# Stick-breaking sums as rounded pairs with alternating score heads, and gates and branch products computed token by token with 512 columns moving

**Profile.** One profiled execution on the slowest core, in us unless ns is written; L12 is line 12 of the kernel. 1 busy time (PEld: TensorE's weight loads), 2 busy tenths in 40 slices (PEclk: granted clock), 3 DMA queues, 4 the chain that ended last, 5 costly groups with the idle time before them and its releaser, 6 DMA issues.

```text
span 2165.3 us, 40750 instructions
## 1 busy us (share of the span) xinstructions
PE 2153.0 (99%) x13860; PEld 1943.4 (90%) x13860; DVE 1545.7 (71%) x2760; ACT 1195.5 (55%) x1972; POOL 706.6 (33%) x342
## 2 busy tenths in 40 slices
PE   8999999999999999999999999999999999999999
PEld 6789989999999988888877899899999999888887
DVE  5767868977777766666567678699777786666665
ACT  5755555477777533333367544454777885333332
POOL 1400006887777500000023000178777774000000
PEclk9999999999999999999999999999999999999999
DMA  6444554555555555555654445545555555555554
GB/s 229 149 145 144 176 187 144 185 175 165 164 160 161 175 194 193 194 193 194 195 191 154 147 147 186 171 150 184 174 158 164 164 159 178 194 192 193 193 193 155
DMA packets 103763, 377.25 MB, mean 174 GB/s; under 512 B 11760, under 2 KB 11760, under 8 KB 103152
## 3 DMA queue, kind: packets, MB, share of 16 engines
q1 hardware_dynamic: 102528, 371.24, 53.8%
q10 hardware_dynamic: 1136, 4.79, 0.6%
HBM read 374.94 MB, written 1.05 MB: 174 GB/s over the span
## 4 chain that ended last, share of the span: by engine, by line
PE 98%; DVE 1%; ACT 0%; DMA 0%; issue 0%; SPq 0%; ACTq 0%; DVEq 0%
PE ps L501 29%; PE ps L502 29%; PE ps L503 29%; PE ps L838 3%; PE ps L509 3%; PE ps L520 1%; PE ps L511 1%; PE ps L644 1%; PE ps L799 1%; PE ps L617 0%; PE ps L605 0%; PE ps L716 0%; DMA raw<-in_stream 0%; PE ps L709 0%; DVE hT L1269 0%; PE ps L632 0%
## 5 line engine op out<-in xcount | busy, mean ns | idle before, releaser
L1121 ACT ACTIVATE w_hi<-raw 128x1024 fp32r<-128x1024 f32 x512 | 523.5, 1054 | 438.3 <-PE ps L503 437.9
L486 POOL TENSOR_TENSOR w_lo<-raw,w_hi 128x1024 fp32r<-128x1024 f32 x264 | 634.0, 2416 | 268.9 <-ACT w_hi L1121 268.9
L501 PE MATMUL ps<-hT,w_hi 128*128 128x256 f32 x2432 | 692.4, 285 | 0.0
L502 PE MATMUL ps<-hT,w_hi 128*128 128x256 f32 x2432 | 688.1, 283 | 0.0
L503 PE MATMUL ps<-hT,w_lo 128*128 128x256 f32 x2432 | 688.0, 283 | 0.0
L501 PEld LDWEIGHTS ps<-hT,w_hi 128*128 128x128 f32 x2432 | 466.7, 192 | 2.1 <-issue 2.1
L502 PEld LDWEIGHTS ps<-hT,w_hi 128*128 128x128 f32 x2432 | 466.7, 192 | 0.1
L503 PEld LDWEIGHTS ps<-hT,w_lo 128*128 128x128 f32 x2432 | 466.5, 192 | 0.0
L501 PE MATMUL ps<-w_hi,wgt_hi 128*128 128x512 f32 x1024 | 398.5, 389 | 0.0
L503 PE MATMUL ps<-w_hi,wgt_lo 128*128 128x512 f32 x1024 | 398.4, 389 | 0.0
L502 PE MATMUL ps<-w_lo,wgt_hi 128*128 128x512 f32 x1024 | 398.4, 389 | 0.0
(11 more groups left out here) (194 smaller groups left out, 2834.5 us busy)
## 6 DMA issues: line engine op xcount, KB each, us to landing
raw<-in_w_u SPq DMA_DIRECT2D x256, 512.0 KB, 3.5
raw<-in_w_v SPq DMA_DIRECT2D x256, 512.0 KB, 3.7
raw<-in_stream SPq DMA_DIRECT2D x192, 512.0 KB, 3.6
arena<-in_bias ACTq DMA_DIRECT2D x2, 1024.0 KB, 6.2
arena<-in_subk ACTq DMA_DIRECT2D x2, 1024.0 KB, 6.1
x<-in_x SPq DMA_DIRECT2D x4, 256.0 KB, 4.9
out<-x SPq DMA_DIRECT2D x4, 256.0 KB, 2.1
arena<-in_params ACTq DMA_DIRECT2D x2, 283.5 KB, 3.4
```

Of the source, the lines that this page charges most:

```text
L486: nc.gpsimd.tensor_tensor(w_lo[:, i, :], raw[:, i, :], w_hi[:, i, :].bitcast(F), ALU.subtract).then_inc(early_ready.sem, 1)
L501: mm(out_, left[0], right[0], start=start, stop=False, skip_group_check=group)
L502: mm(out_, left[0], right[1], start=False, stop=False, skip_group_check=group)
L1121: f(w_hi[:, slot, :], raw[:, slot, :], ACT.Copy).then_inc(hi_ready.sem, 1)
```

**Old kernel.**

| | us |
|---|---|
| median of 3 runs | 2166.24 (2165.2 to 2167.34) |
| the profiled execution, its own time | 2167.15 |
| its span | 2165.3 |
| TensorE busy | 2153.0 (99%) |
| VectorE busy | 1545.7 (71%) |
| ScalarE busy | 1195.5 (55%) |
| GpSimd busy | 706.6 (33%) |
| TensorE's share of the chain that ended last | 98% |

**Task.**

```python
proj = h @ w_in[layer]
(aq, ak, av, bq, bk, bv, cq, ck, cv, gl) = jnp.split(proj, SPLIT_POINTS, axis=-1)   # gl: 3 * 1024 wide
...
z = jnp.einsum('bhqd,bhkd->bhqk', qblk, k).astype(jnp.float32) * scale
log_keep = jnp.where(strict, jax.nn.log_sigmoid(-z), 0.0)
later = lax.cumsum(log_keep, axis=3, reverse=True) - log_keep
a = jnp.where(strict, jnp.exp(jax.nn.log_sigmoid(z) + later), 0.0)
...
up = jnp.einsum('bsnw,nwd->bsnd', branches, w_branch[layer])
gates = jax.nn.sigmoid(gl.reshape(B, S, N_BRANCH, D).astype(jnp.float32)).astype(up.dtype)
merged = jnp.sum(gates * up, axis=2)
x = x + merged @ w_out[layer]
h2 = rms_norm(x, norm2_g[layer])
x = x + peer(h2, peer_wq[layer], peer_subkeys[layer], peer_u[layer], peer_v[layer])
```

**Patch.** It touches four things. The logarithms of the stick-breaking branch are rounded by ScalarE (`round_keep`) and the rest is taken by VectorE (`rest_keep`), so each sum is two fp32r products in place of one of plain fp32; the pieces after it move to later slots. The score products of that branch for two heads that lie on different halves of the rows are issued in turn. The gates and the branch products have 128 tokens as the stationary side and move 512 columns of weights; the gates use one bank for each token tile, are scaled by a per-token factor (VectorE takes tile 0, ScalarE tile 1), and the broadcast product `spread(0)` of that factor is dropped. The merged sum is then by token, so sixteen 128x128 transposes a layer and their split follow (`merged_transposes`, `split_merged`).

```diff
+        _, keep_hi, keep_lo = overlay(("at_gate", [P, GATE], F), ("keep_hi", [P, 6, 512], FR), ("keep_lo", [P, 6, 512], FR))
+        _, sums_r = overlay(("at_mrg", [P, MRG + 512], F), ("sums_r", [P, 2, P], FR))
...
-                def by_feature(bank, n0, signal, parts=(0, 1)):
-
-                    for c2 in parts:
-                        pe.wait_ge(w_ready.sem, w_ready.at(layer, n0 + c2 + 1))
-                        for kc in range(KC):
-                            last = product(ps[:, bank, c2 * T:(c2 + 1) * T],
-                                           [w[:, (n0 + c2) % SLOTS, kc * P:(kc + 1) * P] for w in (w_hi, w_lo)],
-                                           [h[:, kc, :] for h in (hT_hi, hT_lo)], start=(kc == 0), stop=(kc == KC - 1))
-                        last.then_inc((w_used if c2 == 0 else signal).sem, 1)
-
...
+                    pe.wait_ge(side_ev.sem, side_ev.at(layer, max(4, c + 2)))
+                    kt, _, heads = c_heads(c)
+                    n = (2 - kt) * P
+                    for j in range(len(heads)):
+                        for d in range(2):
+                            h = c_heads(c + d)[2][j]
+                            rows = slice(64 * d, 64 * d + 64)
+                            last = mm(ps[:, 4 + (c + d) % 4, j * n:(j + 1) * n],
+                                      qkT[rows, 5, h // 2, kt * P:(kt + 1) * P], qkT[rows, 4, h // 2, kt * P:T],
+                                      start=True, stop=True)
+                            if j == len(heads) - 1:
+                                last.then_inc(side_mm.sem, 1)
+
+                def c_later(c):
+
                     kt, par_, heads = c_heads(c)
-                    pe.wait_ge(side_ev.sem, side_ev.at(layer, max(4, c + 1)))
-                    n = (2 - kt) * P
-                    for j, h in enumerate(heads):
-                        rows = slice(64 * par_, 64 * par_ + 64)
-                        last = mm(ps[:, 4 + c % 4, j * n:(j + 1) * n],
-                                  qkT[rows, 5, h // 2, kt * P:(kt + 1) * P], qkT[rows, 4, h // 2, kt * P:T],
-                                  start=True, stop=True)
-                    last.then_inc(side_mm.sem, 1)
-
-                def c_later(c):
-
-                    kt, par_, heads = c_heads(c)
-                    pe.wait_ge(masks_ready.sem, masks_ready.at(layer, 1))
-                    pe.wait_ge(keep_ready.sem, keep_ready.at(layer, 1 if c < 3 else 2))
+                    pe.wait_ge(keep_split.sem, keep_split.at(layer, 1 if c < 3 else 2))
                     if c >= 2:
                         pe.wait_ge(loga_ready.sem, loga_ready.at(layer, c - 1))
-                    last = mm(ps[:, 6 + c % 2, :], from_here, ce[:, c, :], start=True, stop=(kt == 1))
+                    mm(ps[:, 6 + c % 2, :], sums_r[:, 0, :], keep_hi[:, c, :], start=True, stop=False)
+                    last = mm(ps[:, 6 + c % 2, :], sums_r[:, 0, :], keep_lo[:, c, :], start=False, stop=(kt == 1))
                     if kt == 0:
                         g = (c - 2) // 2
-                        last = mm(ps[:, 6 + c % 2, :].rearrange("p (h q) -> p h q", h=2)[:, :, P:T], ones,
-                                  ce[:, par_, 2 * g * P:(2 * g + 2) * P].rearrange("p (h q) -> p h q", h=2),
-                                  start=False, stop=True)
+                        for part, keep_ in enumerate((keep_hi, keep_lo)):
+                            last = mm(ps[:, 6 + c % 2, :].rearrange("p (h q) -> p h q", h=2)[:, :, P:T], sums_r[:, 1, :],
+                                      keep_[:, par_, 2 * g * P:(2 * g + 2) * P].rearrange("p (h q) -> p h q", h=2),
+                                      start=False, stop=(part == 1))
                     last.then_inc(later_mm.sem, 1)
...
                     5: ((c_transposes, 4),), 8: ((c_transposes, 5),),
-                    10: ((c_scores, 0), (c_scores, 1)), 11: ((c_scores, 2), (c_scores, 3)),
-                    12: ((c_scores, 4),), 13: ((c_scores, 5),),
-                    17: ((ab_transposes, 0),), 21: ((c_later, 0),), 22: ((c_later, 1), (ab_transposes, 1)),
-                    23: ((c_later, 2),), 24: ((c_later, 3),),
-                    25: ((c_later, 4), (ab_transposes, 2)), 26: ((c_later, 5),),
-                    29: ((ab_transposes, 3),), 31: ((c_out, 0), (c_out, 1)),
+                    10: ((c_scores, 0),), 11: ((c_scores, 2),), 13: ((c_scores, 4),),
+                    17: ((ab_transposes, 0),), 23: ((c_later, 0), (ab_transposes, 1)),
+                    24: ((c_later, 1),), 25: ((c_later, 2),), 26: ((c_later, 3), (ab_transposes, 2)),
+                    27: ((c_later, 4),), 28: ((c_later, 5),),
+                    29: ((ab_transposes, 3),), 33: ((c_out, 0), (c_out, 1)),
                     32: ((first_score, 0),), 34: ((first_score, 1),),
...
                 def gate_slot(n):
 
-                    g, c2 = n // 2, n % 2
-                    if g < 2:
+                    cb, k = n // 4, n % 4
+                    slot = N_QKV + n
+                    if n == 0:
                         pe.wait_ge(yc_ready.sem, yc_ready.at(layer, 2))
-                    elif c2 == 0:
-                        pe.wait_ge(gate_ev.sem, gate_ev.at(layer, g - 1))
-                    by_feature(6 + g % 2, N_QKV + 2 * g, gate_mm, (c2,))
+                    pe.wait_ge(w_ready.sem, w_ready.at(layer, slot + 1))
+                    for t in range(TT):
+                        if k == 0 and cb:
+                            pe.wait_ge(gate_ev[t].sem, gate_ev[t].at(layer, cb))
+                        for kc in range(2):
+                            last = product(ps[:, 6 + t, :],
+                                           [a[:, 2 * k + kc, t * P:(t + 1) * P] for a in (hT_hi, hT_lo)],
+                                           [w[:, slot % SLOTS, kc * 512:(kc + 1) * 512] for w in (w_hi, w_lo)],
+                                           start=(k == 0 and kc == 0), stop=(k == 3 and kc == 1))
+                        if k == 3:
+                            last.then_inc(gate_mm.sem, 1)
+                    if k < 3:
+                        last.then_inc(w_used.sem, 1)
...
+                def merged_transposes(n):
+
+                    t, half = n % 2, n // 2
+                    pe.wait_ge(merged_whole.sem, merged_whole.at(layer, n + 1))
+                    transposes(ps[:, (6, 7, 0, 1)[n], :], merged[:, t, half * 512:(half + 1) * 512], 4
+                               ).then_inc(mergedT_mm.sem, 1)
+
                 for u in range(12):
                     n = N_QKV + N_GATE + u
-                    if u < 2:
-                        pe.wait_ge(yb_ready.sem, yb_ready.at(layer, u + 1))
+                    g, k = u // 2, u % 2
                     if u % 4 == 0:
                         pe.wait_ge(y_split.sem, y_split.at(layer, u // 4 + 1))
-                    if u >= 4:
-                        pe.wait_ge(up_taken.sem, up_taken.at(layer, u - 3))
                     pe.wait_ge(w_ready.sem, w_ready.at(layer, n + 1))
-                    for c2 in range(2):
-                        for wc in range(4):
-                            at = wc * 256 + c2 * P
-                            last = product(ps[:, u % 4, c2 * T:(c2 + 1) * T],
-                                           [w[:, n % SLOTS, at:at + P] for w in (w_hi, w_lo)],
-                                           [y_parts[UP_ORDER[u // 4]][:, part, wc, :] for part in range(2)],
-                                           start=(wc == 0), stop=(wc == 3))
-                    last.then_inc(up_mm.sem, 1)
+                    for t in range(TT):
+                        if u == 0:
+                            pe.wait_ge(yb_ready.sem, yb_ready.at(layer, t + 1))
+                        if k == 0 and g >= 2:
+                            pe.wait_ge(up_taken.sem, up_taken.at(layer, 2 * g + t - 3))
+                        for w2 in range(2):
+                            last = product(ps[:, 2 * (g % 2) + t, :],
+                                           [y_parts[UP_ORDER[u // 4]][:, part, 2 * k + w2, t * P:(t + 1) * P] for part in range(2)],
+                                           [w[:, n % SLOTS, w2 * 512:(w2 + 1) * 512] for w in (w_hi, w_lo)],
+                                           start=(k == 0 and w2 == 0), stop=(k == 1 and w2 == 1))
+                        if k == 1:
+                            last.then_inc(up_mm.sem, 1)
+                        if u == 11:
+                            merged_transposes(t)
+                    if k == 0:
+                        last.then_inc(w_used.sem, 1)
+
                 def merged_wait(k, t):
 
-                    if t == 0:
-                        pe.wait_ge(merged_ready.sem, merged_ready.at(layer, k + 1))
+                    if (k, t) in ((1, 1), (2, 0)):
+                        merged_transposes(k + 1)
+                    if k % 2 == 0:
+                        pe.wait_ge(merged_ready.sem, merged_ready.at(layer, k + t + 1))
...
```

(185 more changed lines are left out.)

18 lines of the change are left out of this document (5 added, 13 removed).

**Outcome.** The edit hardly moved the run time (-0.19%).

| | before | changed |
|---|---|---|
| median of 12 runs, us | 2166.22 (2165.2 to 2167.34) | 2162.12 (2158.05 to 2165.17) |
| the profiled execution's own time, us | 2167.15 | 2158.05 |
| its span, us | 2165.3 | 2156.3 |
| TensorE busy, us | 2153.0 | 2138.4 |
| VectorE busy, us | 1545.7 | 1546.2 |

The ratio is 0.9981, with a 95% interval of 0.9974 to 0.9988: 4.1 us, a fifth of a per cent, and not the 12 us of the forecast. The changed kernel's executions lie 7 us apart, those of before 2 us. The profiled one is the shortest.

What follows compares the result with a forecast made beforehand. TensorE, with 98% of the chain, was taken as the bound: about 8.8 us less a layer, partly lost to new waits, leaving about 5.5 to 6, some 12 us over two layers: 2154 us, range 2147 to 2161.

Steps and rivals of the forecast that it cites:

- That TensorE bounds the kernel, and that its own stream shrinks: TensorE has 98% of the chain, almost no idle time; its own sum falls about 8.8 us a layer.
- The gain of the sums themselves: Stick-breaking sums: plain fp32 6.9 us, as two rounded products each 3.7 us, so 3.2 us less a layer.
- the size and place of the new waits: Part of TensorE's saving lost: weight rests 2 to 3 us late, gate banks and last transposes perhaps 0.5 us each.
- late weight rests: VectorE's weight rests around slots 23 to 26 come 2 to 3 us late, behind two added 1.75 us operations.
- The scores: Stick-breaking score groups issued in turn: last two overlap, first two partly, about 1.9 us less.
- The wide products: 36 gate and branch slots: 2.88 us narrow against about 2.73 us wide, 5.2 us less a layer.
- The merged transposes: Sixteen new transposes, at 0.87 us for eight, cost 1.8 us and some switching.
- The forecast's final sum: About 8.8 us less a layer, minus new waits, leaves about 5.5 to 6 us a layer: 2154 us.
- two times 0.5 us: Waits for the gates' single bank per tile and the last transposes ahead of the output product: maybe 0.5 us each.
- The other side: Interleaving slips: late splits hold TensorE 4 us, gate banks wait 1 us at five block changes; about 2168 us; slower 0.05.

Runs made afterwards that it cites:

- the changed kernel's second trace: The changed kernel unaltered, run again beside the others on one chip for another trace: 2162.43 us, ratio 0.9980; its profiled execution took 2162.47 us.

**Why the prediction was wrong.**

**The main cause.** The kernel gained 4.1 us (2166.22 to 2162.12), not 12, because the rounded stick-breaking sums, as placed, cost more than they saved. With only their rounding undone the kernel took 2158.68 us, 3.4 us less than with them. The cause is the order of VectorE's queue. Two new operations of 1.75 us (the rests of the logarithms, `rest_keep`) stand in it ahead of the sums of squares of the next q block, and the subtractions of the first two sums (`c_take_later`), which before stood ahead of those sums of squares, now stand behind them. TensorE needs each subtraction for a later sum, and it waited twice in a layer of a typical execution. It waited 1.0 us for the first subtraction, which stood behind the second rest, the sums of squares and a weight rest. It waited 1.9 us for the second, which stood behind a head norm that itself waited for a power on GpSimd, which the sums of squares release. With the first two subtractions moved forward again the kernel took 2158.28 us, and with the sums of squares one slot earlier as well 2153.26 us: the same instructions, and 8.9 us from the order alone.

The kernel before had the same waits on GpSimd, and they cost nothing. Its timeline of VectorE:

```profile
88.90 0.68 DVE L1374 TENSOR_TENSOR arena<-arena,ps 128x512 f32<-128x512 f32 x1
...
90.64 0.68 DVE L1374 TENSOR_TENSOR arena<-arena,ps 128x512 f32<-128x512 f32 x1
91.23 1.28 DVE L1315 TENSOR_REDUCE qk_ss<-arena 128x8 f32<-128x512 f32 x2
...
93.55 0.69 DVE L1374 TENSOR_TENSOR arena<-arena,ps 128x512 f32<-128x512 f32 x1
95.17 0.69 DVE L1323 TENSOR_TENSOR arena<-arena,qk_rs 128x512 f32<-128x512 f32 x1 [0.93 <-POOL qk_rs L456]
...
98.52 0.69 DVE L1323 TENSOR_TENSOR arena<-arena,qk_rs 128x512 f32<-128x512 f32 x1 [1.53 <-POOL qk_rs L456]
```

There the subtractions of all three first sums (L1374) were done before either head norm (L1323) waited, 0.93 and 1.53 us; TensorE waited for nothing in that stretch. In a trace of median length of the changed kernel the first two subtractions start at 92.90 and 98.47 us in place of 88.90 and 90.64, and both stood in TensorE's way. Counted from the start of slot 0 (9.40 us there, 10.48 us before), the sums of squares start 0.4 us later than before, at 81.2 us, while TensorE begins slot 14 2.2 us earlier, at 47.0 us: TensorE moved forward, and GpSimd's powers did not.

**That TensorE bounds the kernel, and that its own stream shrinks, was right in kind.** Its busy time fell by 14.6 us (2153.0 to 2138.4), where the forecast had 8.8 us a layer, 17.6 us. The profile's chain went from 98% TensorE to 94%, with 3% of VectorE: a stream can shrink and leave holes.

**The gain of the sums themselves was right in kind, and slightly large.** The forecast was 3.2 us a layer. In the kernel of 2153.26 us, where the waits were gone, the stretch with the sums (slots 14 to 34) took 69.1 us against 71.7 us: 2.6 us a layer, a wait of 0.4 us for a weight rest included.

**The step that failed is the size and place of the new waits.** The forecast put 2 to 3 us a layer on late weight rests (`w_lo`). Those cost 0.7 us in all. What it left out was the rest of the queue: it followed the two added operations into the weights' splits, and not to the subtractions of the sums, which the change had placed behind the sums of squares and the head norms. In a trace of median length the stretch was 2.4 us slower than before in layer 0 and 0.8 us slower in layer 1. Measured against the 69.1 us of the better order, the waits and one fall of the clock cost 5.0 us in layer 0 and the waits 3.4 us in layer 1, where the forecast allowed 2 to 3. The Trainium skill, in "PSUM — Partial Sum Buffer", section "Engine vs sequencer instructions", says that the queues of ScalarE, VectorE and GpSimd are strict first in, first out; the trace agrees, with a subtraction whose own input was ready standing behind a head norm that waited 1.53 us.

**A fall of the clock was not in the forecast at all.** In 17 of 22 executions of the changed kernel the mean granted clock was below 1.000; those had a median of 2162.5 us, the five others 2159.1 us. In the trace of one of them the granted clock was 0.62 and 0.53 in two windows of 2 us behind the wait of 1.91 us, between the levels of 2.4 and 1.2 GHz, and the stretch was 1.6 us longer than its twin with the same waits at full clock. With both changes of order, and with the plain sums, the clock was 1.000 in every execution; so it was in the five with only the subtractions moved, where TensorE still waited 1.43 us. The Trainium skill, in "TensorE: Matmul & The Clock Gate", section "A second HAM failure mode: psum-queue depth-cycling", tells of a kernel in which frequent short idle times between groups of matmuls make the clock fall and rise; this trace agrees in kind, with a single fall to half behind waits of 1.0 and 1.9 us. Four layers in the traces had both waits, two in the changed kernel's second trace, one in its first and one with the stick-breaking part alone changed, and the clock fell in two of the four. Why it falls in one and not in the other stays open.

**The scores were right.** Forecast 1.9 us a layer, measured 1.85 us (13.68 to 11.83). The last two groups gave 1.3 us and the first two 0.55 us (1.64 to 1.09); the middle two, which together took 1.07 us already, gave none.

**The wide products were mis-sized.** The forecast was 5.2 us a layer for 36 slots, from 2.88 us for a narrow slot and 2.73 us for a wide one. Its own step of 0.226 us makes 2.71 us of a wide slot, and so 6.1 us a layer. In the branch stage twelve slots at 0.227 us a step gave about 1.9 us. The gate stage gave 1.87 us, and not the 3.5 us that 24 slots were to give: a wide product stepped at 0.232 us there (the mean of 254 steps in a layer), so that a slot saves 24 x 0.120 - 12 x 0.232 = 0.10 us in place of 0.15, and one change of bank cost another 0.25 us a layer. The gate stage's stream is broken by attention pieces, but that alone does not explain the slower step: the ten steps from which the forecast read 0.226 us stand right behind a stick-breaking sum too. The reason stays open.

**The merged transposes were nearly right.** Branch and output stages together lost 0.7 us (0.59 less, 1.31 more); with 1.9 us gained by the wide products, the transposes and their splits cost 2.6 us, against a forecast of 1.8 us, "some switching" and 0.5 us of waits.

**The forecast's final sum was off as well.** 8.8 us less 2 to 3 us for the rests and two times 0.5 us is 4.8 to 5.8 us a layer, not 5.5 to 6: the forecast's own terms give a time of about 2156 us. That the kernel with both changes of order reached 2153.26 us is therefore no proof of the 12 us. Its stages from slot 0 to the output product gained 6.2 and 6.0 us, with smaller savings than forecast and almost none of the waits.

**The other side.** The strongest way to a slower kernel was put at 2168 us, by late splits and gate banks. Late work on VectorE is what happened, by another route; the gate banks held TensorE at one change of block and for 0.25 us. With the stick-breaking part alone changed, the kernel took 2166.36 us, no faster than before.

**What to carry to other kernels.**

Before adding an operation to an engine that works in written order, list everything behind it in that queue, and follow each item to the bounding engine, through other engines too: here the item that mattered fed a short operation on GpSimd and came back. Where the profile of before shows a wait that costs nothing, see which instructions stand behind it and how much later they may come. When a saving fails to show, look for the stage where two equal layers differ, and try the order of the work before taking the saving out.

**What the runs showed of the hardware.**

A GpSimd power on 128x8 elements has no fixed length. Timelines of GpSimd and VectorE for the same pair of operations, in the changed kernel's first trace (two lines) and in its second (two lines):

```profile
91.83 1.64 POOL L472 TENSOR_TENSOR qk_rs<-qk_rs,half_neg 128x8 f32<-128x8 f32 x1
91.86 1.25 DVE L1299 TENSOR_TENSOR w_lo<-raw,w_hi 128x1024 fp32r<-128x1024 f32 x1
```

```profile
91.73 2.74 POOL L472 TENSOR_TENSOR qk_rs<-qk_rs,half_neg 128x8 f32<-128x8 f32 x1
...
91.77 1.21 DVE L1299 TENSOR_TENSOR w_lo<-raw,w_hi 128x1024 fp32r<-128x1024 f32 x1
```

The power took 1.64 us in one and 2.74 us in the other, a difference of 1.10 us, about the length of VectorE's subtraction beside it; with the sums of squares moved earlier it even took 4.41 us. The Trainium skill, in "SBUF — State Buffer", section "Summary: rules for kernel authors", says that a VectorE operation with two inputs from SBUF and a GpSimd operation that reads SBUF block each other, the second to issue waiting until the first ends. The long powers fit that. The first pair does not: there the two ran side by side, for 1.64 and 1.25 us, and neither waited the other out. In both pairs GpSimd's row starts first, by 0.03 and 0.04 us, so the rows do not show what decides, and no run took the subtraction away.

What goes with it is shown. The same pair stands in both layers of three traces with the rounded sums in their first places. In two of the six layers the power took 1.64 us, and these two alone lack the wait of 1.9 us: layer 0 of the changed kernel's first trace, whose stretch took 70.33 us against 72.44 in layer 1, and layer 1 of the kernel with the stick-breaking part alone changed, 70.35 us against 74.06 in layer 0.

The granted clock of TensorE fell to half behind waits of only 1.0 and 1.9 us in a kernel that is otherwise busy all the time, in two layers of the four that had both waits, and one fall cost 1.6 us.
